# Retention state read where it lies, condition loaded as one row, first x tile ahead of the first modulation slice

### Which function is being tuned?

```python
mod = (jax.nn.silu(cond) @ w_ada + b_ada)[:, None, :]          # cond: 1024 numbers
sh1, sc1, g1, sh2, sc2, g2 = jnp.split(mod, 6, axis=-1)
h = rms_norm(x, norm1_g) * (1 + sc1) + sh1
a, st = mixer(h, ...)      # s_new = s * decay + einsum(k * to_end, v), per direction and head
x = x + g1 * a
h = rms_norm(x, norm2_g) * (1 + sc2) + sh2
x = x + g2 * (jnp.square(jax.nn.relu(h @ w_ff1)) @ w_ff2)
```

### What was edited?

Five things. The condition is loaded as one row (4 KB, formerly 512 KB spread over 128 partitions); sigmoid and product work on that row, and two matmuls with a row of ones spread it, after which ScalarE and VectorE copy a half each out of PSUM. x of the first pair is loaded ahead of the first modulation slice, and its sum of squares stands ahead of that slice's sum on VectorE. The retention state is read where it lies: its second store and its load are gone. In the middle pairs the average of the next pair stands earlier on VectorE. Weight piece 6 of `own_mixer` is split one step earlier, and in `output_mlp` half of x is loaded behind the first weight pieces.

```diff
@@ other_tokens, sync
-            sp.dma_start(s["sret"], state[:, :, :, :]).then_inc(s_stored, 16)
...
-            sp.dma_start(cond[:, :], a["cond"].to_broadcast([P, D])).then_inc(cond_loaded, 16)
+            sp.dma_start(cond[0:1, :], a["cond"]).then_inc(cond_loaded, 16)
...
             load_constants(logit_loaded, (logit, "logit"))
+            load_x(0)
             load_modulation(0)
-            load_x(0)
@@ other_tokens, scalar
-            act.activation(sig0, cond[:, :], ACT.Sigmoid).then_inc(sig0_ready, 1)
-            act.wait_ge(cond_ready, 1)
+            act.activation(sig0, cond[0:1, :], ACT.Sigmoid).then_inc(sig0_ready, 1)
+            act.wait_ge(cond_ready, 3)
+            act.activation(cond[:, W:2 * W], acc[:, 1, :], ACT.Copy).then_inc(cond_ready, 1)
@@ other_tokens, tensor
+            pe.wait_ge(cond_ready, 1)
+            for half_ in range(2):
+                pe.matmul(acc[:, half_, :], keep["ones"][0:1, :], cond[0:1, half_ * W:(half_ + 1) * W], start=True, stop=True
+                          ).then_inc(cond_ready, 1)
@@ other_tokens, vector
-            dve.tensor_tensor(cond[:, :], cond[:, :], sig0, ALU.mult).then_inc(cond_ready, 1)
-            dve.wait_ge(cond_ready, 1)
+            dve.tensor_tensor(cond[0:1, :], cond[0:1, :], sig0, ALU.mult).then_inc(cond_ready, 1)
+            dve.wait_ge(cond_ready, 3)
+            dve.tensor_copy(cond[:, 0:W], acc[:, 0, :]).then_inc(cond_ready, 1)
+            dve.wait_ge(cond_ready, 5)
...
+            sum_tiles(0)
             sum_modulation(0)
-            sum_tiles(0)
...
                     if p < PAIRS - 1:
                         rotate(2 * p + 1)
+                        average(p + 1)
...
                     weigh_values(2 * p + 1)
-                    average(p + 1)
+                    if p == PAIRS - 1:
+                        average(p + 1)
@@ own_mixer, splits_at
-            if n == RING - AHEAD:
+            if n == 3:
+                return [RING + 1]
+            if n == 4:
                 return []
@@ own_mixer, sync
                 if n == RING + 1:
-                    sp.wait_ge(*others["s_stored"])
...
                 if n == RING + 2:
-                    sp.dma_start(sret[:, :, :, :], s["sret"]).then_inc(state_loaded, 16)
@@ own_mixer, vector
-                    dve.wait_ge(state_loaded, ONE_BEFORE + 32)
-                    dve.tensor_scalar(sret[:, :, :, :], sret[:, :, :, :], flag[:, 0:1], None, ALU.mult).then_inc(sret_ready, 1)
+                    dve.wait_ge(state_loaded, ONE_BEFORE + 16)
+                    dve.tensor_scalar(sret[:, :, :, :], others["state"][:, :, :, :], flag[:, 0:1], None, ALU.mult).then_inc(sret_ready, 1)
```

More of the change, by code:

```diff
@@ L149, in build @@
         s = {"kml": nc.dram_tensor("mlstm_keys", [TILES, P, W], F32).ap(),
-             "sret": nc.dram_tensor("retention_states", [P, 2, HEADS, HD], F32).ap(),
              "rows": nc.dram_tensor("gate_rows", [HEADS, 2, 2, OWN], F32).ap(),
@@ L264, in other_tokens @@
         rope1 = sq[:, 1, 0:2 * HD].rearrange("p (t a e) -> p t a e", t=2, a=2)
-        sig0 = sq[:, :, :].rearrange("p k n -> p (k n)")[:, 0:D]
+        sig0 = sq[0:1, :, :].rearrange("p k n -> p (k n)")[:, 0:D]
         early = vw[:, :, :].rearrange("p h e -> p (h e)")
@@ L317, in other_tokens @@
         k_stored, v_stored = m.sem("k_stored"), m.sem("v_stored")
-        s_loaded, s_stored, s_step = m.sem("s_loaded"), m.sem("s_stored"), m.sem("s_step")
+        s_loaded, s_step = m.sem("s_loaded"), m.sem("s_step")
         def squares_of(g, c):
@@ L417, in other_tokens @@
             "keys_read": read_of(PAIRS - 1, ("T", 1)), "state_added": (s_step, 2 * SUMS),
-            "k_early": (k_stored, 16 * (TILES - 2)), "k_stored": (k_stored, 16 * TILES), "v_stored": (v_stored, 16 * TILES), "s_stored": (s_stored, 16),
+            "k_early": (k_stored, 16 * (TILES - 2)), "k_stored": (k_stored, 16 * TILES), "v_stored": (v_stored, 16 * TILES), "state": state,
             "mod_ready": (mod_step, 2),
```

### What did one profiled run look like?

The page is one execution under the profiler, slowest core; times in us unless marked ns, Lnnn a source line. Parts: engine busy times, 40 slices in busy tenths (PEclk is TensorE's granted clock), DMA queues, the critical chain, the costliest instruction groups (busy, mean ns, idle before and its releaser), DMA issues. The chain is left out here.

```text
span 900.5 us, 13425 instructions; the slowest of 8 cores (883.6 to 900.5 us)
## 1 busy us (share of the span) xinstructions
PE 828.4 (92%) x5198; PEld 745.8 (83%) x5198; DVE 583.7 (65%) x1225; ACT 374.9 (42%) x641; POOL 32.9 (4%) x35
## 2 busy tenths in 40 slices
PE   0599999899999999999798989998799999999995
PEld 0488997788988888897487878787799999999995
DVE  3887744665756667478588776766657898734431
ACT  3465244342332434335643324442445655533330
POOL 0401000000000000000000000000000000000000
PEclk9899999999999999999999999999699999999997
DMA  7992034334252433346869514330746675545421
GB/s 218 308 300 99 19 90 94 97 93 127 75 162 80 118 102 100 90 131 189 238 141 240 157 48 116 102 119 1 244 125 204 208 256 156 168 151 164 157 74 54
DMA packets 59774, 126.34 MB, mean 140 GB/s; under 512 B 8184, under 2 KB 32376, under 8 KB 58944
## 3 DMA queue, kind: packets, MB, share of 16 engines
q1 hardware_dynamic: 59488, 125.38, 47.0%
q10 hardware_dynamic: 224, 0.12, 0.0%
HBM read 115.17 MB, written 10.17 MB: 139 GB/s over the span
## 5 line engine op out<-in xcount | busy, mean ns | idle before, releaser
L135 PE MATMUL oth_acc<-oth_w,oth_hT 128*128 128x512 f32 x296 | 117.8, 398 | 0.0
L136 PE MATMUL oth_acc<-oth_w,oth_hT 128*128 128x512 f32 x296 | 117.3, 396 | 0.0
L137 PE MATMUL oth_acc<-oth_w,oth_hT 128*128 128x512 f32 x296 | 117.1, 396 | 0.0
L135 PE MATMUL mlp_acc<-mlp_fT,mlp_w 128*128 128x294 f32 x256 | 77.0, 301 | 0.0
L135 PE MATMUL mlp_acc<-mlp_hT,mlp_w 128*128 128x296 f32 x256 | 76.8, 300 | 0.0
L136 PE MATMUL mlp_acc<-mlp_hT,mlp_w 128*128 128x296 f32 x256 | 76.8, 300 | 0.0
L137 PE MATMUL mlp_acc<-mlp_hT,mlp_w 128*128 128x296 f32 x256 | 76.4, 299 | 0.0
L136 PE MATMUL mlp_acc<-mlp_fT,mlp_w 128*128 128x294 f32 x256 | 76.3, 298 | 0.0
L137 PE MATMUL mlp_acc<-mlp_fT,mlp_w 128*128 128x294 f32 x256 | 76.1, 297 | 0.0
L2521 DVE TENSOR_TENSOR mlp_w<-mlp_raw,mlp_w 128x1024 fp32r<-128x1024 f32 x36 | 44.0, 1223 | 37.4 <-ACT mlp_w L2416 37.4
L974 DVE SCALAR_TENSOR_TENSOR oth_ada<-oth_ada,oth_cond 128x256 f32<-128x256 f32 x96 | 38.7, 423 | 45.0 <-DMA oth_ada<-in_w_ada 43.9
(11 more groups left out here) (365 smaller groups left out, 2047.2 us busy)
## 6 DMA issues: line engine op xcount, KB each, us to landing
first_raw<-in_w_ff SPq DMA_DIRECT2D x32, 512.0 KB, 4.2
mlp_raw<-in_w_ff SPq DMA_DIRECT2D x32, 512.0 KB, 3.9
oth_ada<-in_w_ada SPq DMA_DIRECT2D x96, 128.0 KB, 2.4
own_w_raw<-in_w_heads SPq DMA_DIRECT2D x24, 512.0 KB, 4.2
oth_stage<-in_w_ada SPq DMA_DIRECT2D x8, 1024.0 KB, 13.5
x<-in_x_other SPq DMA_DIRECT2D x5, 1040.0 KB, 9.6
oth_w_raw<-in_w_in SPq DMA_DIRECT2D x8, 512.0 KB, 12.7
oth_w_raw<-in_w_in SPq DMA_DIRECT2D x4, 1024.0 KB
```

The costliest lines, as they stand in the source:

```text
L135: pe.matmul(acc, left(1, k), right(0, k), start=(first and k == 0), stop=False)
L136: pe.matmul(acc, left(0, k), right(1, k), start=False, stop=False)
L137: last = pe.matmul(acc, left(0, k), right(0, k), start=False, stop=(final and k == n - 1))
```

### What were the times without the change?

| | |
|---|---|
| measured, three runs | 907.63 us median, 897.12 to 912.31 |
| the profiled execution's own time | 902.32 us |
| its span, slowest core (all cores) | 900.5 us (883.6 to 900.5) |
| PE busy | 828.4 us (92%) |
| DVE busy | 583.7 us (65%) |
| ACT busy | 374.9 us (42%) |
| first 20 us of the span | PE 0.00 us busy, DMA share 0.75, 207 GB/s |
| 20 to 40 us | PE 10.91 us busy, DMA share 0.99, 313 GB/s |
| 40 to 60 us | PE 17.77 us busy, DMA share 0.93, 286 GB/s |
| 60 to 80 us | PE 20.00 us busy, DMA share 0.68, 233 GB/s |
| 440 to 460 us | PE 14.91 us busy, DMA share 0.52, 167 GB/s |
| 640 to 645 us | PE 2.15 us busy, DMA share 1.00, 340 GB/s |

### Did it help?

Change in run time: -1.2%.

The kernel after the change takes 895.85 us (median of 20 runs), the kernel before 912.05 us over the same number. The ratio is 0.9883, with a 95% interval of 0.9844 to 0.9923: about 10.7 us less (912.05 x 0.0117), by the interval 7.0 to 14.2 us.

The account below looks back on a forecast made before the run. TensorE was taken as busy 92% of the span, the gain being its idle time in four places. 1.7 + 1.5 + 3.0 + 1.0 = 7.2 us from 905 us gave 898 us, range 889 to 908.

Parts of the forecast that it names:

- The start: Start of the kernel, paced by DMA: the one-row condition takes 0.5 MB out of the queue, saving 1.7 us.
- The pairs: TensorE's waits for the mean's power in the pairs: the earlier average saves 1.5 us of the 3.7 us after 75 us.
- Piece 6 one step earlier: Own mixer, TensorE's 5.1 us wait: ScalarE splits at 440 us, VectorE ends its half about 3.0 us sooner.
- The state's store and load: Retention state's store and load, 1 MB, leave a queue that has room there: credited with nothing.
- The MLP: MLP's first residual: weight pieces 2 and 3 land earlier, x and norm constants still needed; 1 us of 2.9 us saved.
- the strongest way to slower: At the start, a late condition or first-slice sum holds the queue; DMA runs dry 5 us or more, about 911 us.

### Why was the prediction right, and where a term was not?

The main cause: the change took idle time from TensorE in three places, the start, the pairs and the own value pieces, and no one part carries it. By the parts made alone, loading the condition as one row gave 4.1 us (2.2 to 6.0), splitting weight piece 6 one step earlier 2.9 us (0.6 to 5.2), reading the retention state in place 2.8 us (1.1 to 4.6), the earlier average 1.4 us (-0.4 to 3.4), and x ahead of the first slice 0.2 us (-2.2 to 2.5). They add up to 11.4 us; the whole change gave 10.7 us (ratio 0.9883, 0.9844 to 0.9923). More than half of it is in one stretch, the own value pieces, which fell from 43.8 to 37.7 us. Two parts meet there: with the state read in place alone the stretch took 40.8 us, with piece 6 split earlier alone 40.6 us.

The forecast was 898 us by a sum of 7.2 us; measured were 895.85 us and 10.7 us. Direction and range held, and the sum was 3.5 us too small. That 898 lies so near 895.85 is in part luck: the sum was taken from 905 us, 7 us below the 912.05 us of the kernel before. Term by term:

- **The start: 1.7 us, from 0.5 MB less at 313 GB/s.** With the condition as one row alone, the first product on weights started at a median of 27.1 in place of 28.8 us: 1.7 us, or 0.8 us against the earliest start among kernels that leave this part as it was (27.9 us). The whole change brought 26.2 us, and x ahead of the slice alone 28.0 us. The row path was no burden: on core 7 the two matmuls ended at 8.54 us and the copies at 9.26 us, x was there at 9.07 us, and VectorE first summed its squares and came to the first slice at 14.38 us. Why the timed gain of the row alone is 4.1 us is open; its interval reaches down to 2.2 us.
- **The pairs: 1.5 us of the 3.7 us of waits for the mean's power.** As far as the runs tell, right in size. With the average moved ahead alone the time fell by 1.4 us (-0.4 to 3.4), and the stretch took 322.2 us, against 323.9 to 325.4 us in the kernels without it. The waits vanished; 3.7 us was core 7's figure and the highest, the median over the cores was 2.1 us. On core 7 they cost more than their length, by the clock: after a wait of 2.8 us that ended at 180.3 us the granted clock was 0.60 and 0.55 of full speed in the next two stretches of 2 us, between the two levels of 1.2 and 2.4 GHz and near the lower. By an estimate from these two figures that is up to 1.7 us of work (2 x 0.40 + 2 x 0.45).
- **Piece 6 one step earlier: 3.0 us.** Right. Alone it took the own value pieces from 43.8 to 40.6 us, the longest wait of core 7 from 5.1 to 2.2 us, and the time down by 2.9 us.
- **The state's store and load: nothing, since the queue has room there.** This is the step that failed. The DMA share of 0.52 that it rests on is that of 440 to 460 us, but the store is issued at 424.62 us on core 7, and from 424 to 436 us the share was 1.02, at 300 GB/s: there was no room. ScalarE waited then, 4.97 us on core 7, for weight piece 5, with the gate rows and the split of piece 6 behind it in its own order. With the state read in place alone that wait was 0.47 us on core 7 (medians over the cores 3.5 and 1.6 us), the own value pieces took 40.8 in place of 43.8 us and the time was 2.8 us less. With the store kept and only issued behind pieces 5 and 6, the piece was issued 1.1 us earlier, counted from the first own product, but taken only 0.5 us earlier, the own value pieces took 43.0 us and the time did not move (ratio 0.9999, 0.9977 to 1.0022). Kernels with the store ahead took 43.8 to 44.5 us there, so moving it gave 0.8 to 1.5 us and leaving it out 3.0 to 3.7 us: most of the gain comes only when the bytes are gone, and a smaller part is the place in the queue. The exact shares are open, and the load was not tried apart from the store.
- **The MLP: 1 us of 2.9 us.** Nothing of it can be seen: on core 7 the wait is 2.8 us after. It is also no wait of every core: TensorE's longest one there was 0.5 to 3.5 us over the cores before (median 0.5 us) and 0.5 to 3.2 us after (median 1.1 us). The weights did come sooner, but on core 7 VectorE then waited 3.36 us for the norm constants behind both halves of x, and the first residual started 12.3 us after the first load was issued (614.56 to 626.86 us), 12.7 us before (630.50 to 643.16 us). The prediction named that limit and should have taken the whole microsecond back. On that core before, the wait of 2.9 us was followed by a granted clock of 0.65, 0.50, 0.50 and 0.64 in the stretches of 2 us from 644 to 652 us, so it cost more than its length too. This part was not run alone.

DMA while the second store ran, core 7 before (columns: stretch, its length, busy us of PE, PEld, DVE, ACT and POOL, granted clock, DMA share, GB/s):

```profile
424.00:436.00 12.00, 12.00 (x53) 8.03 (x51) 9.18 (x9) 4.74 (x5) 0.00 (x0) 1.00 1.02 300
```

The MLP's wait as VectorE sees it, core 7 after:

```profile
626.66 0.17 DVE L2596 SCALAR_TENSOR_TENSOR mlp_gain<-mod,mlp_norm 128x8 f32<-128x8 f32 x1 [3.36 <-DMA mlp_final<-in_final]
```

The granted clock in the pairs of the kernel before, core 7, in stretches of 2 us (columns as above), around the wait that the earlier average removed:

```profile
178.00:180.00 2.00, 0.00 (x0) 0.00 (x0) 1.29 (x6) 0.00 (x0) 0.63 (x1) 1.00 0.26 68
180.00:182.00 2.00, 1.73 (x8) 1.73 (x9) 1.12 (x5) 0.00 (x0) 0.22 (x1) 0.60 0.19 67
182.00:184.00 2.00, 2.00 (x12) 2.00 (x11) 0.83 (x4) 0.00 (x0) 0.00 (x0) 0.55 0.42 131
184.00:186.00 2.00, 2.00 (x19) 2.00 (x19) 1.94 (x5) 0.00 (x0) 0.00 (x0) 1.00 0.30 87
```

TensorE stood still through 178 to 180 us, then worked at a mean clock little over half of full speed to 184 us, and at full speed again after. That agrees with the Trainium skill, "TensorE: Matmul & The Clock Gate", section "What's actually happening", by which the array runs at half clock after it has been idle.

What the prediction named as the strongest way to slower, the first slice's sum behind the sums of squares and so a late fourth slice, did not happen: on core 7 the first two slices were summed back to back from 14.38 to 19.03 us, and the queue went on at 17.55 us.

### What carries over to other kernels?

Read the share of DMA in the stretch where a transfer runs, not near it: it was 1.02 from 424 to 436 us, where the store ran, and 0.52 from 440 to 460 us. Then ask which engine waits for a load during that transfer, and what else stands behind the wait in that engine's program order; a store and a load of 512 KB each, reckoned at nothing, were worth 2.8 us. When several loads must all land before an engine can go on, moving one of them ahead bought nothing here (ratio 0.9998); leaving bytes out did (0.9955). A wait of TensorE after which the granted clock falls costs more than its length. And for a difference of about one per cent do not trust one core (16.3 us on core 7 for 10.7 us measured), nor a stage of one trace before its spread over traces with that stage unchanged is known.

### What did the runs show of the hardware that was not expected?

The spread load of the condition, one 4 KB row to 128 partitions, is slower than its bytes: at the 313 GB/s of 20 to 40 us, 512 KB would take an estimated 1.7 us, and on core 7 it was issued at 0.74 us and in use at 7.33 us. Nothing else large is issued ahead of it, and DMA moves little while it looks busy; core 7 before, columns as above:

```profile
3.00:4.00 1.00, 0.00 (x0) 0.00 (x0) 0.00 (x0) 0.00 (x0) 0.00 (x0) 1.00 0.63 152
4.00:5.00 1.00, 0.00 (x0) 0.00 (x0) 0.00 (x0) 0.00 (x0) 0.00 (x0) 1.00 0.89 131
5.00:6.00 1.00, 0.00 (x0) 0.00 (x0) 0.00 (x0) 0.00 (x0) 0.00 (x0) 1.00 0.80 83
...
8.00:10.00 2.00, 0.00 (x0) 0.00 (x0) 1.23 (x1) 0.39 (x1) 0.00 (x0) 1.00 1.07 340
```

The same view after, with x behind the row:

```profile
5.00:6.00 1.00, 1.00 (x2) 0.48 (x3) 0.00 (x0) 0.00 (x0) 0.00 (x0) 1.00 1.03 408
6.00:8.00 2.00, 2.00 (x3) 0.44 (x2) 0.00 (x0) 0.00 (x0) 0.00 (x0) 1.00 0.98 326
```

Over the eight cores the spread condition was in use at 4.66 to 7.36 us, the single row at 2.14 to 2.46 us. Core 7 is one of the slow ones; other traces with the spread load have it in use at 4.2 to 7.7 us. The start of the kernel after moves 1040 KB of x, issued at 1.57 us, into use by 9.07 us.

Whether a store issued right behind a load delays it is not settled. From issue to use, piece 5 took a median over the cores of 7.8 to 8.8 us in the five traces with the store ahead of it, 8.2 us with the store behind it, and 7.4 and 7.8 us in the two without that store. By the Trainium skill, "DMA: Bandwidth & Descriptors", section "Queues, rings and completion order", completion is not first in, first out per issuing engine; no run here shows a completion out of order.
